# Queries with the tokens as the stationary operand, and six early gathers, in a two-layer kernel on eight cores

## What was changed

The products for the queries (`q1r`, `q0` and `q_b`) hold the tokens as the stationary operand, in two halves of the array side by side, and their results are turned back by products with the identity; for the first, the product with `fold_wide` also adds the two halves. The norm's sum for ckv comes out on all partitions at once (a product 512 wide), so its spreading product is gone and the reciprocal is 512 wide. In layer 0 the first six gathers go into places of `big` that `cin` fills later, and one cin tile less is sent ahead of the tokens. The last three tiles of set 4, its turn and the third group's scores are used between the first tokens. In layer 1 the turn of the rows comes behind the first tile of set 5, the first half of the scores has a bank of its own and the top-k starts on it; the one-hot steps work on both halves at once.

```diff
--- before.py
+++ after.py
@@ -95,8 +95,9 @@
 RELEASED_AT = {tile: n for n, tile in enumerate(RELEASED)}
 
 BESIDE = {"wq1": 1, "mod6": 1 + TPW}
-CIN_FIRST, CIN_EARLY = 2, 4
+CIN_FIRST, CIN_EARLY = 2, 3
 CIN_TILES = 3 * TPW
+FREE_PLACES = 6
 
 
 TOPK_PARTS = 10
@@ -144,6 +145,10 @@
             at_tiles.append(take(slots, user, RELEASED_AT[tile_] + layer * NT))
         n = last + 1
         for t in range(COUNT[layer]):
+            if layer == 0 and t < FREE_PLACES:
+
+                at_tokens.append((SLOTS + CIN_EARLY + t, 1, ("pool_mixed", 1)))
+                continue
             at_tokens.append(take(range(SLOTS - GSLOTS, SLOTS), ("combined", FIRST[layer] + t + 1), n + layer * NT + t))
     return at_tiles, at_tokens
 
@@ -251,6 +256,7 @@
         kr_sq = scratch(KV)
         kr_parts = kr_sq
         k_inv = ckv_sq[:, 0, :]
+        r_ckv = ckv_sq[:, 1, :]
         hq = scratch(QC * QS, "p (c t) -> p c t", c=QC)
         hq_sq = scratch(QC * QS, "p (c t) -> p c t", c=QC)
         hp = scratch(2 * P)
@@ -279,7 +285,7 @@
         eps = sb("eps", [P, 1])
         iota = sb("iota", [P, TOPK])
         warm = sb("warm", [P, 8])
-        r_ckv = sb("r_ckv", [P, KB])
+        fold_wide = sb("fold_wide", [P, QS])
         pair_wide = sb("pair_wide", [P, STRIP])
         first_wide = sb("first_wide", [P, 2 * QS])
         r_hq = sb("r_hq", [P, 1])
@@ -324,9 +330,10 @@
         coef = [sb(f"coef{k}", [P, BAND]) for k in range(3)]
 
         work = sb("work", [P, 6 * TOPK * TOPK])
+        hq_rows, q_rows = work[:, 0:Q_LORA], work[:, Q_LORA:2 * Q_LORA]
         cand = work[:, 0:TOPK * TOPK]
         rep = work[:, TOPK * TOPK:2 * TOPK * TOPK]
-        eq = [work[:, (2 + k) * TOPK * TOPK:(3 + k) * TOPK * TOPK].rearrange("p (n a) -> p n a", a=TOPK) for k in range(2)]
+        eq = work[:, 2 * TOPK * TOPK:4 * TOPK * TOPK].rearrange("p (h n a) -> p h n a", h=2, a=TOPK)
         u = work[:, NC * NT:2 * NC * NT].rearrange("p (c t) -> p c t", c=NC)
         cv = [work[:, 2 * NC * NT + k * NC * TOK:2 * NC * NT + (k + 1) * NC * TOK].rearrange("p (c t) -> p c t", c=NC)
               for k in range(2)]
@@ -366,12 +373,20 @@
 
         pool_means = PS[:, 0, 288:288 + GROUPS * NT].rearrange("p (o k t) -> p k o t", o=2, k=2)
 
+        def score_bank(layer, k, dims):
+
+            return 5 if (layer, k, dims) == (1, 0, 1) else k % 2
+
         def half_rows(b, h, n):
             return PS[64 * h:64 * h + n, b, :]
 
         def two_strips(b, h):
 
             return PS[64 * h:64 * h + 64, b, 0:D // 4]
+
+        def cin_part(k):
+
+            return k // TPW if k < 2 * TPW else k - 2 * TPW + 2
 
         block = ctx.enter_context(nc.Block())
 
@@ -423,7 +438,8 @@
                 if k == CIN_EARLY:
 
                     e.wait_ge(S["dots"], NT - 3)
-                e.dma_start(big[:, k * TILE:(k + 1) * TILE], cin_t[k]).then_inc(S[f"cin_landed{k // TPW}"], 16)
+                    e.wait_ge(S["combined"], FREE_PLACES)
+                e.dma_start(big[:, k * TILE:(k + 1) * TILE], cin_t[k]).then_inc(S[f"cin_landed{cin_part(k)}"], 16)
             stream("mod5")
 
             e.wait_ge(S["key_scores"], len(GROUP_AT[0]))
@@ -464,6 +480,7 @@
             for wide_, name in ((pair_wide, "pair"), (first_wide, "first")):
                 n = wide_.shape[1] // 2
                 g.tensor_copy(wide_[:].rearrange("p (k n) -> p k n", k=2), const(name).unsqueeze(2).broadcast_to([P, 2, n]))                    .then_inc(S["wide"], 1)
+            g.tensor_tensor(fold_wide[:], ident[:, 0:QS], ident[:, QS:2 * QS], ALU.add).then_inc(S["wide"], 1)
 
 
             for k in range(NC // 2):
@@ -606,46 +623,47 @@
                 lo = c % strips * ROPE
                 ins = mm(PS[lo:lo + ROPE, 6, :], w1[:, c, P:P + ROPE], xa[:, c, :], start=c < strips, stop=c >= NC - strips)
             ins.then_inc(S["kr_strips"], 1)
+            e.wait_ge(S["ckv_sq"], KVC)
+            for m in range(KVC):
+                ins = mm(PS[:, 0, :], ones[:, 0:1].broadcast_to([P, P]), ckv_sq[:, m, :], start=m == 0, stop=m == KVC - 1)
+            ins.then_inc(S["ckv_ss"], 1)
+
             qx = slice(T, T + WIN)
-            for c in range(NC):
-                ins = mm(PS[:, 7, 2 * QS:3 * QS], w1[:, c, 0:P], xa[:, c, qx], start=c == 0, stop=c == NC - 1)
-            ins.then_inc(S["ring_used"], 2)
+
+            def hq_half_sums(w, lo, n):
+
+                for i in range(HC):
+                    for s in range(2):
+                        ins = mm(PS[s * QS:(s + 1) * QS, 1, lo:lo + n], xa[:, s * HC + i, qx], w[:, s * HC + i, 0:n],
+                                 start=i == 0, stop=i == HC - 1)
+                return ins
+
+            e.wait_ge(S["x_scaled"], 1)
+            hq_half_sums(w1, 2 * P, P).then_inc(S["ring_used"], 2)
             e.wait_ge(S["kr_parts"], 1)
             mm(PS[0:ROPE, 6, :], const("fold"), kr_parts, start=True, stop=True).then_inc(S["kr_out"], 1)
-            w = tile("q0", 0)[:].rearrange("p (c n) -> p c n", c=NC)
-            for m in range(2):
-                for c in range(NC):
-                    ins = mm(PS[:, 7, m * QS:(m + 1) * QS], w[:, c, m * P:(m + 1) * P], xa[:, c, qx], start=c == 0,
-                             stop=c == NC - 1)
+            hq_half_sums(tile("q0", 0)[:].rearrange("p (c n) -> p c n", c=NC), 0, 2 * P).then_inc(S["hq_sums"], 1)
+            mod_tile(1, 0)
+            e.wait_ge(S["hq_rows"], 1)
+            e.wait_ge(S["wide"], 3)
+            for m in range(QC):
+                ins = mm(PS[:, 7, m * QS:(m + 1) * QS], hq_rows[:, m * P:(m + 1) * P], fold_wide[:], start=True, stop=True)
             ins.then_inc(S["hq_out"], 1)
-            mod_tile(1, 0)
-
-            e.wait_ge(S["ckv_sq"], KVC)
-            for kc in range(KB):
-                for m in range(KVC):
-                    ins = mm(PS[:, 0, kc:kc + 1], ckv_sq[:, m, kc * P:(kc + 1) * P], ones[:, 0:1], start=m == 0,
-                             stop=m == KVC - 1)
-            ins.then_inc(S["ckv_ss"], 1)
+            mod_tile(1, 1)
             e.wait_ge(S["hq_sq"], 1)
-
-            e.wait_ge(S["x_scaled"], 1)
             for m in range(QC):
                 ins = mm(PS[0:QS, 1, 0:1], hq_sq[:, m, :], ones[:, 0:1], start=m == 0, stop=m == QC - 1)
             ins.then_inc(S["hq_ss"], 1)
-            mod_tile(1, 1)
-            e.wait_ge(S["ckv_r"], 1)
-            for kc in range(KB):
-                ins = mm(PS[:, 2, kc * P:(kc + 1) * P], r_ckv[:, kc:kc + 1].broadcast_to([P, P]), ident, start=True, stop=True)
-            ins.then_inc(S["ckv_spread"], 1)
-            e.wait_ge(S["hq_r"], 1)
-            mm(PS[:, 1, 0:QS], r_hq[0:QS, :].broadcast_to([QS, P]), ident[0:QS, 0:QS], start=True, stop=True)\
-                .then_inc(S["hq_spread"], 1)
-
+
+            e.wait_ge(S["ckv_rt"], 1)
             w = [tile("p", k)[:].rearrange("p (c n) -> p c n", c=NC) for k in range(2)]
             for c in range(NC):
                 for k in range(2):
                     ins = mm(PS[k * WIN:(k + 1) * WIN, 0, 0:CH], xa[:, c, qx], w[k][:, c, :], start=c == 0, stop=c == NC - 1)
             ins.then_inc(S["ring_used"], 3)
+            e.wait_ge(S["hq_r"], 1)
+            mm(PS[:, 1, 0:QS], r_hq[0:QS, :].broadcast_to([QS, P]), ident[0:QS, 0:QS], start=True, stop=True)\
+                .then_inc(S["hq_spread"], 1)
 
             e.wait_ge(S["kvb_landed"], 16)
             e.wait_ge(S["ckv_n"], 1)
@@ -666,15 +684,24 @@
 
             e.wait_ge(S["qb_landed"], 16)
             e.wait_ge(S["hq_n"], 1)
+            for c in range(QC):
+                for s in range(2):
+                    ins = mm(PS[s * QS:(s + 1) * QS, 1, 0:Q_LORA], hq[:, c, :], qbw[:, c, s * Q_LORA:(s + 1) * Q_LORA],
+                             start=c == 0, stop=c == QC - 1)
+            ins.then_inc(S["q_sums"], 1)
+            mod_sum(1)
+            e.wait_ge(S["q_turnable"], 1)
+
+            def turn_queries(out_, a, n):
+
+                s, a = divmod(a, Q_LORA)
+                return mm(out_, q_rows[:, a:a + n], ident[:, s * QS:(s + 1) * QS], start=True, stop=True)
+
             for j in range(PAIRS):
-                for c in range(QC):
-                    ins = mm(PS[:, 1, j * QS:(j + 1) * QS], qbw[:, c, j * P:(j + 1) * P], hq[:, c, :], start=c == 0, stop=c == QC - 1)
+                turn_queries(PS[:, 1, j * QS:(j + 1) * QS], j * P, P)
             for h in range(HEADS):
-                a = HEADS * NOPE + h * ROPE
-                for c in range(QC):
-                    ins = mm(PS[0:ROPE, 2, h * QS:(h + 1) * QS], qbw[:, c, a:a + ROPE], hq[:, c, :], start=c == 0, stop=c == QC - 1)
+                ins = turn_queries(PS[0:ROPE, 2, h * QS:(h + 1) * QS], HEADS * NOPE + h * ROPE, ROPE)
             ins.then_inc(S["q_out"], 1)
-            mod_sum(1)
 
             e.wait_ge(S["pooled"], 1)
             mm(PS[0:ROPE, 0, 0:T], rconst("rot"), kr[0:ROPE, T:KV], start=True, stop=True).then_inc(S["kr_rot"], 1)
@@ -797,14 +824,14 @@
                 e.wait_ge(S["qT"], half + 2)
```

(81 more changed lines are left out.)

## What the kernel has to compute

```python
def reference(x, c, ctx, c_ctx, mod_w, mod_b, ...):          # x: 1 x 256 x 1024, two layers, float32
    for i in range(2):
        mod = (silu(c) @ mod_w[i] + mod_b[i]) -> six rows of 1024     # "sets" of modulation rows
        xm = modulate(rmsnorm(x, norm_mix[i]), mod[0], mod[1])
        if i == 0:
            h = xm @ w_in                              # 384 query, 256 + 32 key/value, 512 pool columns
            q = rope_heads(rmsnorm(rmsnorm(h_q, q_a_norm) @ q_b_w, q_norm))      # 8 heads of 96
            kv = rmsnorm(ckv, kv_a_norm) @ kv_b_w      # for 256 context and 256 own tokens
            y = [attention(q, k, v), multiscale_pool(h_pool)] @ w_out
        else:
            bg, cg, hv = split(xm @ c_w_in)            # 1024 -> 3 x 1024
            y = (bg * conv3(cg * hv)) @ c_w_out
        x = x + mod[2] * y
        xf = modulate(rmsnorm(x, norm_ffn[i]), mod[3], mod[4])
        # peer: per token and head top 16 of 128 keys in each half, top 16 of their 256 sums
        eid, g = product_key_topk(xf @ wq, keys)       # 128 experts a token
        a = gelu(dot(xf, u_tab[eid]))
        x = x + mod[5] * sum(g * a * v_tab[eid])
    return x
```

## Where the time went without the edit

| | before |
|---|---|
| median of 3 runs | 492.58 us (491.65 to 493.07) |
| span of the profiled execution (slowest core, core 1) | 492.6 us |
| median span of cores 0 to 3, 4 to 7 | 490.9, 486.8 us |
| busy PE, DVE, ACT, POOL | 386.0, 236.4, 91.4, 71.4 us |
| moved by DMA | 160.30 MB, mean 325 GB/s |

### Profiler output for the unedited kernel

The page is one execution under the profiler, slowest core; times in us unless marked ns, Lnnn a source line. Parts: engine busy times, 40 slices in busy tenths (PEclk is TensorE's granted clock), DMA queues, the critical chain, the costliest instruction groups (busy, mean ns, idle before and its releaser), DMA issues.

```text
span 492.6 us, 5110 instructions; the slowest of 8 cores (484.4 to 492.6 us)
## 1 busy us (share of the span) xinstructions
PE 386.0 (78%) x1898; PEld 150.0 (30%) x1898; DVE 236.4 (48%) x511; ACT 91.4 (19%) x239; POOL 71.4 (14%) x95
## 2 busy tenths in 40 slices
PE   3767999999999788678788987389769576776773
PEld 1203375724482321311111211123345222222220
DVE  0334125878777326376457643212328566533443
ACT  3200010134230220222112211200013022111111
POOL 4000000000000002133232330000100422322330
PEclk9955987886556776566765557569876755555555
DMA  8999999999999999999999999999999999999993
GB/s 234 339 345 343 336 349 344 329 343 349 331 278 284 305 347 341 341 339 339 345 322 336 342 330 334 345 339 341 321 343 342 269 320 347 345 330 341 345 341 124
DMA packets 23101, 160.30 MB, mean 325 GB/s; under 512 B 2564, under 2 KB 2948, under 8 KB 4260
## 3 DMA queue, kind: packets, MB, share of 16 engines
q1 hardware_dynamic: 13428, 90.76, 55.2%
q0 software_dynamic: 9648, 69.21, 41.6%
HBM read 159.83 MB, written 0.13 MB: 325 GB/s over the span
## 4 chain that ended last, share of the span: by engine, by line
DMA 42%; PE 35%; issue 8%; DVE 7%; SPq 3%; ACT 2%; another core or an unknown queue 1%; ACTq 0%; POOLq 0%; DVEq 0%
DMA ring<-uv,index 27%; DMA ring<-mod_t 13%; PE PS L845 5%; PE PS L556 4%; PE PS L601 4%; DVE ring L1385 3%; SPq L388 3%; DMA ring<-uv,halves 2%; PE PS L685 2%; PE PS L658 2%; PE PS L738 2%; PE PS L717 1%; PE PS L714 1%; PE PS L731 1%; PE PS L524 1%
## 5 line engine op out<-in xcount | busy, mean ns | idle before, releaser
L845 PE MATMUL PS<-ring,coef 128*32 128x256 f32 (+1 forms) x392 | 89.3, 725 | 61.1 <-ACT coef L1070 33.2
L1385 DVE CUSTOM_DVE_ANT_0 ring<-ring,PS 128x1024 f32<-128x1024 f32 x66 | 80.6, 1221 | 103.4 <-DMA ring<-uv,index 85.4
L497 POOL DMA_INDIRECT ring<-uv,index x65 | 61.5, 946 | 347.9 <-DVE index L1330 216.3
L1065 ACT ACTIVATE gelus<-dots 128x1 f32<-128x1 f32 x66 | 13.4, 203 | 174.4 <-DVE dots L1385 174.4
L845 PEld LDWEIGHTS PS<-ring,coef 128*32 128x32 f32 (+1 forms) x392 | 12.5, 137 | 104.4 <-ACT coef L1070 55.4
L832 PE MATMUL PS<-x_rows,pick_two 98*128 98x512 f32 x64 | 37.9, 694 | 0.0
L524 PE MATMUL PS<-ring,scol 128*32 128x512 f32 (+1 forms) x192 | 28.2, 709 | 10.9 <-DMA ring<-mod_t 10.9
L832 PE MATMUL PS<-x_rows,pick_row 98*128 98x512 f32 x68 | 34.9, 610 | 0.0
L832 PEld LDWEIGHTS PS<-x_rows,pick_row 98*128 98x128 f32 x68 | 14.8, 270 | 44.1 <-issue 35.6
L556 PE MATMUL PS<-big,xf 128*34 128x512 f32 (+1 forms) x128 | 22.5, 570 | 1.5 <-DVE xf L1302 1.5
L832 PEld LDWEIGHTS PS<-x_rows,pick_two 98*128 98x128 f32 x64 | 15.8, 305 | 24.6 <-issue 24.5
(11 more groups left out here) (255 smaller groups left out, 450.3 us busy)
## 6 DMA issues: line engine op xcount, KB each, us to landing
ring<-mod_t SPq DMA_DIRECT2D x37, 1024.0 KB, 19.0
big<-cin_t SPq DMA_DIRECT2D x12, 1024.0 KB, 19.9
big<-mod_t SPq DMA_DIRECT2D x11, 1024.0 KB, 19.6
ring<-wout_t SPq DMA_DIRECT2D x4, 1024.0 KB, 9.7
ring<-wq_t SPq DMA_DIRECT2D x4, 1024.0 KB, 8.0
ring<-cout_t SPq DMA_DIRECT2D x4, 1024.0 KB, 33.5
big<-wq_t SPq DMA_DIRECT2D x4, 1024.0 KB, 31.3
ring<-win_t SPq DMA_DIRECT2D x3, 1024.0 KB, 33.1
```

Source lines behind the costliest of these rows:

```text
L497: g.indirect_dma_start(ring[slot][:], None, uv[layer], bass.IndirectOffsetOnAxis(ap=index[:, group, col:col + 1], axis=0))\
L845: ins = mm(PS[rows_ * h:rows_ * h + count, 2, 0:cols], band[:, NT - 1 - col:NT - 1 - col + count], ring[TOKEN_AT[n][0]][:, D + h * cols:D ...
L1065: ch(act(gelus[:, n:n + 1], dots[:, n:n + 1], ACT.Gelu))
L1385: v_.tensor_tensor_reduce(out=first, in0=first, in1=PS[:, b:b + 2, :].rearrange("p b t -> p (b t)"), scale=1.0, scalar=0.0, op0=ALU.mult, ...
```

## Timing with the edit

The kernel needs nearly the same time, 0.36% less.

| | before | after |
|---|---|---|
| median | 492.65 us (20 executions beside it) | 491.44 us (20) |
| ratio, 95% interval | | 0.9964 (0.9947 to 0.998) |
| span of the profiled execution, slowest core | 492.6 us (core 1) | 490.8 us (core 7) |
| mean of the eight cores' spans, profiled execution | 488.8 us | 486.8 us |
| busy PE, DVE | 386.0, 236.4 us | 350.6, 236.5 us |

What follows compares the result with a forecast made beforehand. Transfers at about 340 GB/s were taken to set the pace, except in two stretches where the queues run partly dry. 492.6 - 4 (first stretch) - 2 (second) - 0.4 (six free places) = 486.2 us, range 481.5 to 491 us.

Steps and rivals of the forecast that it cites:

- The queues are full nearly everywhere: Whole kernel: transfers set the pace at about 340 GB/s most of the time; twice the queues run partly dry.
- The first dry stretch: 135 to 165 us, slots given back too slowly by a busy TensorE: lacks 5.1 us, 4 counted as returned.
- TensorE's way to the attention: Query and ckv products ahead of the attention: shorter by 6.1 us in sum, of which 5 are kept.
- From set 5 to the second gathers: Layer 1, turn and residual hidden, top-k sooner, one-hots shorter: 3 us at most, 2 returned by the dry queues.
- the second dry stretch: 358 to 395 us, while the second layer's indices are worked out: the transfers lack 2.7 us, 2 counted as returned.
- The gains add: Whole kernel: the returns of 4, 2 and 0.4 us are summed, 492.6 to 486.2 us.
- The way to slower: Six more gathers delay set 4's last tiles, first combines stall: 3 us lost, 495.6 us; chance of slower 0.08.
- the six places: Free places taken by early gathers in layer 0: no bytes less, queues nearly full there, 0.4 us counted.

## Looking back

### Why the change gave 0.36% and not 1.3%

**The main cause: with all bytes the queues are full nearly everywhere, the change takes no byte away, and the dry time that a shorter engine path could fill was much smaller on the mean core than on the slowest one.** The kernel moves 160.3 MB before and after, and the mean rate of the slowest core went from 325 to 327 GB/s. From the stretches of all eight cores, the kernel before lacked, against 340 GB/s, about 2.0 us between 135 and 165 us and 20 x 60/340 = 3.5 us between 375 and 395 us on the mean core. After, it lacked 0.4 and 2.1 us. That is 3 us of difference, and the mean span fell by 2.0 us (one profiled execution of each kernel).

The engines' path did get shorter. With 12.6 MB fewer transfers in both kernels the changed one was 7.4 us faster (481.5 against 488.9 us), where with all bytes it was less than 2 us faster. And 3.1 MB more in the changed kernel, on their way when the second layer's gathers begin, cost 9.7 us, about their full transfer time (9.3 us). In the profiled executions of both kernels, and of every variation that left the bytes behind this point alone, the mean core ended 108.7 to 110.9 us after its second layer's gathers began. The end therefore moves with the start of these gathers, and the change brought that start only 2.5 us ahead.

Point by point:

- *The queues are full nearly everywhere, so only dry stretches can be given back.* Right, and the most useful step.
- *The first dry stretch is worth 5.1 us, of which 4 come back.* This is the step that failed. The number was read on core 1, the slowest core, where 282 GB/s flowed from 135 to 165 us. Core 5 had 335 GB/s in the same stretch of the same execution, and the mean core lacked 2.0 us, not 5.1, of which 1.6 came back:

```profile
core 1: us, PE busy (x) PEld busy (x) DVE busy (x) ACT busy (x) POOL busy (x), PEclk, DMA share, GB/s
135.00:165.00 30.00, 26.73 (x126) 15.70 (x124) 20.09 (x20) 6.86 (x16) 0.00 (x0) 0.61 0.95 282
```

```profile
core 5: us, PE busy (x) PEld busy (x) DVE busy (x) ACT busy (x) POOL busy (x), PEclk, DMA share, GB/s
135.00:165.00 30.00, 25.24 (x119) 14.44 (x120) 17.76 (x18) 5.89 (x13) 0.00 (x0) 0.64 1.00 335
```

The metric is the slowest of eight. In the profiled execution of the changed kernel core 1 took 4.6 us less (488.0 us), but core 7 was the slowest one, at 490.8 us. Which core is the slowest changes from execution to execution: in 28 others of the kernel before, each of the eight was it at least twice, and core 1 twice only.

- *TensorE's way to the attention loses 6 us.* Right up to the key products, which start 6.6 us sooner on the mean core (80.5 to 73.9 us), more than the 4.3 us counted up to there. Wrong up to the scores, where 1.7 us were left. The forecast took TensorE's chain as the only one. Next to it ran set 1: its tiles land up to 77 us, VectorE adds the last one at 89.4 us, and the sum on TensorE stands ahead of the queries' turn. TensorE idled 6.1 us there and then had the clock at 0.50 until 104 us. With that sum moved behind the second product for v the first scores came at 104.2 us, not 109.3, but the whole kernel stood at 0.9953 (0.9925 to 0.9981) of the kernel before, not distinguishable from 0.9964. So this miss did not decide the result.
- *From set 5 to the second gathers 2 to 3 us are saved.* Right for the start: with this part, the early gathers and set 4's new place alone the second gathers start 3.2 us sooner, and the time was 0.9959 (0.9925 to 0.9993) of the kernel before. The mean span fell by 1.5 us only, and of the second dry stretch the whole change gave back 1.4 us (3.5 to 2.1) where 2 were counted. That what is sent ahead of the gathers still has to land when they start sooner would explain this; it was not tested.
- *The gains add: 4 + 2 + 0.4 us.* Not borne out, and why is open. The query and ckv part (the products with the tokens stationary and the 512-wide norm) alone measured 0.9958, everything else (six early gathers, set 4 between the tokens, the shorter way behind set 5) alone 0.9959, both together 0.9964, with intervals that leave room for a sum. The two parts filled different stretches. On the mean core the query part took the first from 2.0 to 0.7 us and left the second at 3.5; the rest left the first (2.3 us) and took the second from 3.5 to 1.7. The whole did both (0.4 and 2.1 us), and yet its mean span (486.8 us) is no shorter than with the query part alone (486.5 us).
- *The way to slower*, six gathers that disturb set 4's last tiles: not seen. Everything but the query part, run alone, was not slower (0.9959). What the six places are worth by themselves was not measured.

The two limits lie close together. Taking 12.6 MB (37 us) away gave only 5 to 6 us in the kernel before, since the gathers then wait for indices while the queues are nearly idle (59 GB/s on the slowest core from 358 to 376 us). Alone, neither a shorter path nor fewer bytes pays in full.

### What to carry to other kernels

Where the queues are full on average, write down bytes over rate as a floor first, and credit a shorter engine path only with the dry time that it fills, on all cores and not on the slowest alone. Do not add the gains of two parts before they were measured together. A cheap test of whether a stage has room in its queues is to add a few megabytes there that nobody waits for: here they cost about their full transfer time. It speaks only for the stage in which they travel. Taking bytes away tells how far behind the next limit lies, here 5 to 6 us.

### What the runs showed of the hardware

Cores 6 and 7 seem to share a rate. From 395 to 420 us of the profiled execution after, core 7 (the slowest) moved 277 GB/s and core 6 (the fastest, 480.8 us) 376 GB/s, where both move about 340 in most stretches:

```profile
core 6: us, PE busy (x) PEld busy (x) DVE busy (x) ACT busy (x) POOL busy (x), PEclk, DMA share, GB/s
395.00:420.00 25.00, 19.52 (x91) 6.18 (x90) 15.51 (x40) 7.29 (x21) 8.43 (x9) 0.50 1.01 376
```

```profile
core 7: us, PE busy (x) PEld busy (x) DVE busy (x) ACT busy (x) POOL busy (x), PEclk, DMA share, GB/s
395.00:420.00 25.00, 16.28 (x80) 5.18 (x80) 16.89 (x49) 7.03 (x21) 7.76 (x8) 0.57 0.86 277
```

The mean of their spans, 485.8 us, is near that of all cores, 486.8 us. In 3 more of the 20 executions of the changed kernel one of the two took 480.7 to 481.5 us and the other 490.4 to 491.2 us. The reading that one core gets what the other does not, so that the slowest core's span is partly a matter of how a pair divides its rate, fits this, but no run tests it. The Trainium skill, in HBM Reference, under Specifications, says that the two cores of an HBM domain share about 716 GB/s; the 376 + 277 = 653 GB/s of this stretch and the usual 2 x 340 stay below that.

TensorE's clock was 0.50 of full speed (1.2 GHz) from 90 to 104 us on core 7 after, behind 6.1 us in which it did nothing, and 0.81 on core 1 before, where it had worked through. Work that was taken off TensorE ahead of a wait was partly paid for by slower work behind it: four passes of 128x512 took 3.7 us there (the chain's 96.15 us), against 2.3 us before.
